# A hybrid attention and SSD layer on eight cores: cast weight blocks stored in DRAM as two halves of 1024 columns

### What does this kernel compute?

```python
# x: (8, 2048, 2048) float32; every core has one x[b]
proj = x @ w_in                                    # (b, 2048, 10280)
q, k, v, f_logit, z_att, z_ssd, xbc, dt_raw = split(proj)
att = fox_attention(q, k, v, log_sigmoid(f_logit + b_forget))   # 8 heads x 128, causal
att = att * silu(z_att)
xbc = silu(causal_depthwise_conv(xbc, conv_w, conv_b))
xs, Bm, Cm = split(xbc)
y = ssd_chunked(xs, softplus(dt_raw + dt_bias), -exp(a_log), Bm, Cm) + d_skip * xs
y = gated_group_rmsnorm(y, z_ssd, ssd_norm_w)      # 8 groups x 256
mixed = concatenate([att, y])                      # 3072 wide
out = layer_norm(2 ** 0.25 * x + mixed @ w_out)
```

### Which lines change?

The weight blocks of iterations 1 to 7 move from `wpack` to a tensor `whalf`, where a block is stored as two halves of 128 x 1024; `w_out` is stored in the same way. A row of a block, 2048 contiguous float32 numbers before, is two separate rows of 1024 now. Each load is still one instruction into the same place in SBUF (or `wob`), with the same priority and the same duration in the scheduler. The blocks of iteration 0, the x loads and the later loads of `wob` keep their form.

```diff
-    wpack = nc.dram_tensor("wpack", [128, wtot], F32, kind="ExternalInput").ap()
-    w_out = nc.dram_tensor("w_out", [24, 128, D], F32, kind="ExternalInput").ap()
+    wpack = nc.dram_tensor("wpack", [128, w0tot], F32, kind="ExternalInput").ap()
+    whalf = nc.dram_tensor("whalf", [7, 10, 2, 128, 1024], F32, kind="ExternalInput").ap()
+    w_out = nc.dram_tensor("w_out", [24, 2, 128, 1024], F32, kind="ExternalInput").ap()
...
+    def halves(tile, src):
+        return (tile[:, :].rearrange("p (a w) -> p a w", a=2), src.rearrange("a p w -> p a w"))
+
     def slab_load(name, prio, gate=()):
         s = slot_of(*name)
         o = woffs[name]
-        DMA("pool", [(slots[s][:, :], wpack[:, o:o + 2048])], "slot%d" % s, list(gate), [b_slot[s]], prio,
+        if name[1] > 0:
+            pair = halves(slots[s], whalf[name[1] - 1, KORD.index(name[0])])
+        else:
+            pair = (slots[s][:, :], wpack[:, o:o + 2048])
+        DMA("pool", [pair], "slot%d" % s, list(gate), [b_slot[s]], prio,
             1 << 20, 300.0 if prio < -990 or name[1] > 1 else 230.0, after=pro_bufs if s >= NSLOT else ())
...
     for n in range(10):
-        DMA("pool", [(wob[n], w_out[14 + n])], "wc%d" % (n % 2), [], [b_wob[n]], start[14 + n] + 8, 1 << 20, 200.0,
+        DMA("pool", [(wob[n].rearrange("p (a w) -> p a w", a=2), w_out[14 + n].rearrange("a p w -> p a w"))], "wc%d" % (n % 2), [], [b_wob[n]], start[14 + n] + 8, 1 << 20, 200.0,
...
-            DMA("pool", [(ap[:, :], w_out[kb])], "wo%d" % kb, [], [buf], pr, 1 << 20)
+            DMA("pool", [halves(ap, w_out[kb])], "wo%d" % kb, [], [buf], pr, 1 << 20)
```

More of the change, by code:

```diff
@@ L401, in build_program @@
     woffs, wtot = wpack_plan()
+    w0tot = 1024 + 10 * 2048
     coffs, ctot = cp_layout()
@@ L1216 @@
                        np.asarray(ln_b, np.float32)[0])
-    wo = np.ascontiguousarray(np.asarray(w_out, np.float32)[0].reshape(24, 128, D))
+    wo = np.ascontiguousarray(np.asarray(w_out, np.float32)[0].reshape(24, 128, 2, 1024).transpose(0, 2, 1, 3))
+    w0 = np.ascontiguousarray(wpack[:, :1024 + 10 * 2048])
+    wh = wpack[:, 1024 + 10 * 2048:].reshape(128, 7, 10, 2, 1024)
+    order = [4, 0, 5, 1, 2, 3, 6, 7, 8, 9]
+    wh = np.ascontiguousarray(wh[:, :, order].transpose(1, 2, 3, 0, 4))
     nc, _ = build_program()
@@ L1221 @@
         xt = np.ascontiguousarray(x[b].T.reshape(4, 4, 128, 4, 512).transpose(3, 0, 2, 1, 4).reshape(4, 4, 128, 2048))
-        in_maps.append({"x_tok": np.ascontiguousarray(x[b]), "xT": xt, "wpack": wpack, "w_out": wo, "cpack": cpack})
+        in_maps.append({"x_tok": np.ascontiguousarray(x[b]), "xT": xt, "wpack": w0, "whalf": wh, "w_out": wo, "cpack": cpack})
     res = run_bass_kernel_spmd(nc, in_maps, core_ids=list(range(NCORES)))
```

### What did one profiled run look like?

One profiled execution on the slowest core, in us unless ns is written; L12 is line 12 of the kernel. 1 busy time (PEld: TensorE's weight loads), 2 busy tenths in 40 slices (PEclk: granted clock), 3 DMA queues, 4 the chain that ended last, 5 costly groups with the idle time before them and its releaser, 6 DMA issues.

```text
span 1673.6 us, 31910 instructions; the slowest of 8 cores (1664.3 to 1673.6 us)
## 1 busy us (share of the span) xinstructions
PE 1635.6 (98%) x9108; PEld 801.4 (48%) x9108; DVE 1135.5 (68%) x2342; ACT 849.6 (51%) x1979; POOL 883.6 (53%) x1377
## 2 busy tenths in 40 slices
PE   5999999999999999999999999999999999999997
PEld 2454544544555455445554455455545544444443
DVE  2676777767876887678668876777778666444444
ACT  2767665665665666666666666666566610000000
POOL 2164564655664667468556765656567523222221
PEclk9999999999999999999999999999999999999999
DMA  9955954593457345644652473239556776445431
GB/s 169 149 79 92 134 97 93 114 123 91 104 103 131 81 92 110 112 97 85 126 87 73 89 139 64 54 77 157 110 112 126 197 194 189 138 139 139 139 95 76
DMA packets 180538, 191.33 MB, mean 114 GB/s; under 512 B 118828, under 2 KB 137132, under 8 KB 175980
## 3 DMA queue, kind: packets, MB, share of 16 engines
q1 hardware_dynamic: 164348, 126.89, 31.4%
q0 software_dynamic: 16016, 62.40, 23.5%
HBM read 198.74 MB, written 39.85 MB: 143 GB/s over the span
## 4 chain that ended last, share of the span: by engine, by line
PE 92%; DMA 4%; issue 1%; DVE 1%; ACT 1%; SPq 0%; POOL 0%; another core or an unknown queue 0%; DVEq 0%; ACTq 0%; POOLq 0%
PE bank L544 91%; DMA mixd<-att 1%; DMA xq<-xT 1%; DMA rowb<-arowd 1%; DMA mixd<-yn 1%; DMA xtok<-xsf 0%; SPq L603 0%; DVE xt L577 0%; PE bank L833 0%; ACT L555 0%; SPq L605 0%; PE bank L762 0%; ACT u L555 0%; ACT dec L555 0%; DVE acc L577 0%
## 5 line engine op out<-in xcount | busy, mean ns | idle before, releaser
L544 PE MATMUL bank<-xq,slab 128*128 128x512 bf16 x3072 | 726.0, 380 | 0.0
L544 PE MATMUL bank<-slab,xq 128*128 128x512 bf16 x2048 | 480.7, 379 | 1.1 <-DMA slab<-wpack 1.1
L544 PEld LDWEIGHTS bank<-xq,slab 128*128 128x128 bf16 x3072 | 293.9, 98 | 304.9 <-issue 3.9
L577 DVE SCALAR_TENSOR_TENSOR acc<-u,cst,acc 128x512 f32<-128x512 f32 x384 | 328.1, 857 | 51.5 <-ACT acc L555 38.8
L544 PEld LDWEIGHTS bank<-slab,xq 128*128 128x128 bf16 x2048 | 197.2, 98 | 211.4 <-issue 1.5
L555 ACT ACTIVATE dec<-rowb,nb 128x128 bf16<-128x128 f32 x512 | 202.2, 397 | 28.1 <-PE bank L544 16.2
L555 ACT ACTIVATE P<-bank,boff 128x512 bf16<-128x512 f32 x192 | 131.1, 683 | 68.7 <-PE bank L544 67.8
L544 PE MATMUL bank<-wo,mTa 128*128 128x512 bf16 x704 | 163.7, 379 | 0.0
L555 ACT ACT_TABLE_LOAD x14 | 18.0, 1283 | 273.6 <-DVE st L1169 270.3
L577 DVE SCALAR_TENSOR_TENSOR xt<-xt,bank 128x512 f32<-128x512 f32 x64 | 43.9, 685 | 141.1 <-PE bank L544 140.8
L566 POOL TENSOR_TENSOR xdd<-xtok,dtde 128x256 bf16<-128x256 bf16 x120 | 83.1, 692 | 85.3 <-PE bank L544 62.9
(11 more groups left out here) (113 smaller groups left out, 2197.8 us busy)
## 6 DMA issues: line engine op xcount, KB each, us to landing
slab<-wpack POOLq DMA_DIRECT2D x80, 512.0 KB, 8.7
rowb<-arowd SPq DMA_DIRECT2D x128, 256.0 KB, 4.0
xt<-x_tok SPq DMA_DIRECT2D x16, 1024.0 KB, 5.0
out<-xt SPq DMA_DIRECT2D x15, 1024.0 KB, 4.3
gbc<-growd SPq DMA_DIRECT2D x32, 256.0 KB, 5.2
mixd<-yn SPq DMA_DIRECT2D x128, 64.0 KB, 2.3
xq<-xT POOLq DMA_DIRECT2D x15, 512.0 KB, 33.8
wo<-w_out POOLq DMA_DIRECT2D x11, 512.0 KB, 9.6
```

The lines of the kernel that those rows point to most:

```text
L544: fns.append(lambda e, o=o, a=a, b=b, s=s, t=t: e.matmul(o, a, b, start=s, stop=t))
L577: return p.op("dve", [lambda e: e.scalar_tensor_tensor(out=o, in0=a, scalar=s, in1=b, op0=op0, op1=op1)], dve_us(n, nptr) + (0.12 if nptr ...
```

### How fast was the old version?

| what | value |
| --- | --- |
| time, median of 3 runs | 1671.68 us (1671.24 to 1672.45) |
| profiled execution, its own time | 1675.15 us |
| profiled execution, span of the slowest core (core 1) | 1673.6 us |
| spans of the 8 cores | 1664.3 to 1673.6 us |
| busy: VectorE, ScalarE, GpSimd | 1135.5, 849.6, 883.6 us |
| hardware DMA queue | 164348 packets, 126.89 MB, 31.4% of 16 engines |
| slab loads | 80 of 512 KB (bfloat16), median 8.7 us from issue to landing |
| granted TensorE clock, mean of each core | 0.996 to 0.998 |

### What did the forecast say?

The prediction took TensorE to bound the kernel, 1635.6 us busy in a span of 1673.6. Its sum was 1671.7 - 1.7 = 1670.0 us, range 1664.5 to 1674.5 us.

### Did it help?

Run time stayed within half a per cent, down by 0.17%.

The changed kernel took 1671.24 us against 1672.45 us (medians of 19 runs each). The ratio is 0.9983, with a 95% interval of 0.9975 to 0.9992: 0.17% faster, or about 2.8 us (1.3 to 4.2). Some runs of every kernel were disturbed (the cores of one die at a lower granted clock); the ratios leave these out, so they do not follow from the two medians.

The account below looks back on a forecast made before the run.

Parts of the forecast that it names:

- transfers of the other queue that wait behind shorter pieces: Row load, store and transpose behind the 200 to 400 us losses: the only path to a gain, about 1.7 us.
- nothing that a load does there can shorten it: From 400 us on TensorE is busy all the time, so loads there can give no gain.
- A fifth of the 8.4 us back: TensorE's idle time from 60 to 400 us and in the output stage, 8.4 us: about 1.7 us of it returns.
- The store of 19.83 us: Behind the 200 to 400 us losses, with a 17.31 us row load and 5.68 us transpose; might wait less behind shorter pieces.
- The share of the queue grows by a half: Software queue, 23.5%: smaller pieces cost more per byte, early stages lose more, kernel takes 1677 us; slower by over 0.2%: 0.13.
- GpSimd had room: GpSimd's queue: it issues the same number of transfers and has room at 883.6 us busy.

### Why was the prediction right, and where its sizes were off?

The prediction was 1670.0 us, 1.7 us less than before, through transfers of the other queue that wait behind shorter pieces in the early stages. The measured ratio, 0.9983 (0.9975 to 0.9992), is 2.8 us (1.3 to 4.2). The direction was right, and so was the path: shorter block pieces, a row load that lands sooner, less idle time of TensorE. That a transfer waits behind a piece, as the prediction put it, no record shows.

The main cause: while the blocks of iteration 1 come in, near 190 to 210 us, a row load of SyncE's queue is under way beside four block loads issued within 3 us. With whole pieces it took 16.5 to 18.5 us on the eight cores, with half pieces 11.3 to 12.5 us; GpSimd's wait for it fell from 9.6 to 12.1 us to at most 6.4 us. On the core that lost most, the next row load counts too (26.1 us before, 21.2 us after). What TensorE lost between 200 and 250 us, on average 2.2 us a core and 6.1 us on the worst, fell to zero on all eight. (On that worst core about 1.6 of the 6.1 us is a granted clock of 0.50 right behind the waits.) The stop follows the form of these ten blocks alone. With contiguous halves in iteration 1 it was 0.0 to 0.2 us in four kernels (the change itself, and three that leave other blocks whole). With whole pieces in iteration 1 it was 1.6 to 2.4 us in four kernels, two of which had the later blocks halved. When 17 of the 20 blocks of iterations 1 and 2 were cut to 64 columns, it was zero too. That block traffic makes it, and that contiguous halves of these ten blocks remove it, is therefore shown. The measured times bear this out only in part. The three kernels with contiguous halves in iteration 1 and something else whole lie 1.8 us under the kernel before in mean span, on average. The three with whole pieces in iteration 1 lie 0.4 us under it. The difference, 1.4 us, is an estimate from single differences good to 0.6 us each.

- **From 400 us on "nothing that a load does there can shorten it": this was right.** Every core of both kernels needed 1267 us from there to the end, to within 0.5 us. With only iterations 3 to 7 and the output blocks halved the kernel took 0.9995 (0.9978 to 1.0013) of the time before. With iterations 1 to 7 halved and the output blocks whole it took 0.9975 (0.9956 to 0.9993).
- **"A fifth of the 8.4 us back" was too small.** The fifth was a guess with no row behind it, and that 1.7 us lies within the measured 1.3 to 4.2 us is partly luck. The term was taken over all idle time after 60 us alike. It should have been split by place. The stop at 200 to 250 us came back whole, as the wait was cut by nearly half and TensorE had work to fill what was left. One late transfer costs TensorE only what exceeds its slack, so a third off the transfer took all off the stop.
- **The store of 19.83 us, put beside the row load as a second place to gain, did not shorten.** The distance from this store to the copy that waits for it was 19.0 us before and 19.8 us after, as the mean of the cores, and 3.5 us with most of the traffic of those blocks left out. Block traffic makes this wait, but the length of the pieces does not change it. The stretch from 300 to 400 us kept 1.5 us of excess (2.1 before).
- **"The share of the queue grows by a half", the way to a slower kernel, did not come.** It went from 23.5% to 23.7%: by the medians two pieces of 2048 bytes take 346 ns where one of 4096 took 324, 7% more; by the means from 400 to 1300 us, over eight cores, it is 419 against 410 ns, 2% more.
- **GpSimd had room, but the issue was not free.** Each block load takes it 769 ns to issue instead of 617 (medians), and its busy time rose from 883.6 to 899.4 us. TensorE did not wait for it.
- **The move to a contiguous place was not in the prediction, and the gain needs it.** Contiguous whole pieces took 1.0010 (0.9996 to 1.0024) of the time before, and halves that lie far apart 1.0013 (0.9997 to 1.0030). In the second the stop was down to 1.2 us, but its block loads took 14.3 us from issue to landing (median, one core) against 12.9, and the next stretch lost 5.6 us.

The two profiles differ by 5.1 us in the mean span of the cores, more than was measured. Of that, 2.5 us lie in the first 200 us. They need not belong to the change: the kernels with contiguous whole pieces and with scattered halves, which both gained nothing, are as low there as the changed kernel, and the ten profiles scatter there from 2.2 to 5.1 us above the shortest, without regard to the form of the blocks.

What stays open is the rest beside the 2.2 us of the stop, and the split by iteration as measured in time. Halves everywhere but in iteration 1 left the stop at 1.7 us and yet took 0.9981 (0.9965 to 0.9998); halves in iterations 1 and 2 removed it and yet took 0.9990 (0.9976 to 1.0003). A single pair of kernels therefore does not show that the stop is the time gained. Part of it is scatter: the change, the kernel with halves in iterations 1 and 2, and the one with halves in 1 to 7 issue the same transfers up to 400 us, and their profiles lose 1.5, 4.4 and 3.3 us from 300 to 400 us. Another part may be given back there, since a core that comes earlier finds the same late store; this was not isolated. Open too is how shorter pieces speed the row load up: whether by turns between the queues, by the transfers ahead of it in its own queue, or by traffic of other cores was not tested.

### What carries over to other kernels?

When small transfers of one queue share DMA engines with bulk loads of another, look for the one small transfer that comes late in the middle of a burst, not at the idle total: halving the bulk pieces took a third off its delay and removed 2.2 us of lost time of TensorE, the mean of the cores, for nearly no DMA time. Such a gain is bounded by the stops that exist; here most of the block traffic of two iterations, taken away, was worth 0.45%. When cutting pieces, keep the halves of a block contiguous in DRAM, and test layout and length apart.

### What did the runs show of the hardware?

- For casting loads into SBUF, the packet records have 324 ns for a piece of 4096 bytes written and 173 ns for one of 2048 (medians; 12.6 and 11.8 bytes per ns).
- The number of packets rose by 13152. The 84 blocks that go to SBUF account for 84 x 128 = 10752. The ten output blocks that go to DRAM first were 16 packets of 32 KB each before, with source and target both contiguous, and are 256 of 2 KB after: 10 x 240 = 2400.
- The cost of placement depends on the length of the pieces: whole rows 650 KB apart cost nothing measurable against contiguous ones (1.0010 of the time for contiguous ones), while halves in such rows, about 290 KB from each other, made the block loads slower (14.3 against 12.9 us, median of core 2) and took away the gain.
- A stop of TensorE can cost clock as well. On one core it waited 1.8 and then 2.4 us, and the granted clock was 0.50 from 229 to 232 us and 1.00 from there on; in the changed kernel it was 1.00 throughout these 50 us.
